# First projection over all tiles before the second, second weights late, row scaling on POOL

### What does this kernel compute?

```python
def _rmsnorm(x, g):
    xf = x.astype(jnp.float32)
    y = xf * lax.rsqrt(jnp.mean(xf * xf, axis=-1, keepdims=True) + RMS_EPS)
    return (y * g.astype(jnp.float32)).astype(x.dtype)

h = _rmsnorm(x, norm_g[l])
proj = h @ w_in[l]                    # (S, 2048) @ (2048, D_IN)
(qa, kca, vca, ksa, vsa, kwa, vwa, za, ga,
 qb, kb, vb, zb) = jnp.split(proj, offsets, axis=-1)
...
kc = _compress(_rope(_heads(kca, N_KV_A, HEAD_DIM_A)), cmp_k_pos[l], cmp_k_w1[l], cmp_k_w2[l])
vc = _compress(_heads(vca, N_KV_A, HEAD_DIM_A), cmp_v_pos[l], cmp_v_w1[l], cmp_v_w2[l])
... three attentions over qa (compressed, selected blocks, window), gated; one banded attention over qb
x = x + jnp.concatenate([y_a, y_b], axis=-1) @ w_out[l]
return _rmsnorm(x, final_g)
```

### What does the change do?

The first weights are asked for without waiting for the first tile of x. The whole first projection runs over all 16 tiles, then the whole second one. The second's weights (w1) are asked for when x tile 13 has landed, those of QA0 (w2) when w1 has landed, w1k after the first projection's last block, w1v after the second's. Scaling the rows moves from ACT to POOL. In the common list the gain multiplication of tile t+2 ("prep") now stands ahead of "xs" and "xm" of tile t+3.

```diff
+W1_AT = 13
...
 def plan_order():
     o = Order()
-    for nm in ("w0", "w1"):
-        o.add("load", nm)
-    o.add("xs", 0)
-    o.add("xm", 0)
-    o.add("prep", 0)
-    o.add("xs", 1)
-    o.add("xm", 1)
-    o.add("prep", 1)
+    o.add("load", "w0")
+    for t in range(2):
+        o.add("xs", t)
+        o.add("xm", t)
+        o.add("prep", t)
     o.add("xs", 2)
+    o.add("xm", 2)
     for t in range(NT):
+        o.dense(KC_KS_KW, t)
         if t + 2 < NT:
-            o.add("xm", t + 2)
-        o.dense(KC_KS_KW, t)
+            o.add("prep", t + 2)
         if t + 3 < NT:
             o.add("xs", t + 3)
-        if t == 5:
-            for tt in range(6):
-                o.dense(VC_VS_VW, tt)
-        elif t > 5:
-            o.dense(VC_VS_VW, t)
-        if t == 6:
-            o.add("load", "w2")
-            o.add("load", "ga")
-        if t + 2 < NT:
-            o.add("prep", t + 2)
+            o.add("xm", t + 3)
+        if t + 3 == W1_AT:
+            o.add("load", "w1")
+    o.add("load", "w2")
+    o.add("load", "ga")
     o.add("load", "w1k")
+    for t in range(NT):
+        o.dense(VC_VS_VW, t)
     o.add("load", "w1v")
...
             elif nm == "w2":
-                e.wait_ge(p.pe_pm, blk_of(KC_KS_KW, 6).n + 1)
+                e.wait_ge(p.d_w[R1], 32)
             elif nm == "w0":
-
-                e.wait_ge(p.d_x[0], 16)
+                pass
             elif nm == "w1":
 
-                e.wait_ge(p.d_x[1], 32)
+                e.wait_ge(p.d_x[W1_AT % 3], 16 * (W1_AT // 3 + 1))
...
+    def normalise(t):
+        e.wait_ge(p.dve_rstd, t + 1)
+        if t >= 2:
+            e.wait_ge(p.pe_tr, 2 * t - 2)
+        e.tensor_scalar(out=p.HB[t % 2], in0=p.XIN[t % 3], scalar1=p.RSTD[:, t:t + 1], scalar2=None, op0=ALU.mult
+                        ).then_inc(p.pool_hb, 1)
...
-    def normalise(t):
-        e.wait_ge(p.dve_rstd, t + 1)
-        if t >= 2:
-            e.wait_ge(p.pe_tr, 2 * t - 2)
-        e.mul(out=p.HB[t % 2], in_=p.XIN[t % 3], mul=p.RSTD[:, t:t + 1]).then_inc(p.act_hb, 1)
```

More of the change, by code:

```diff
@@ L642, in alloc @@
     p.pe_s, p.pe_pv, p.pe_nbt, p.pe_o = sem("pe_s"), sem("pe_pv"), sem("pe_nbt"), sem("pe_o")
-    p.act_sq, p.act_ss, p.act_hb = sem("act_sq"), sem("act_ss"), sem("act_hb")
+    p.act_sq, p.act_ss, p.pool_hb = sem("act_sq"), sem("act_ss"), sem("pool_hb")
     p.act_pm, p.act_kr, p.act_kt, p.act_hid, p.act_cmp = (sem("act_pm"), sem("act_kr"), sem("act_kt"), sem("act_hid"),
@@ L709, in sync_program @@
             if t < NT:
-                e.wait_ge(p.act_hb, t - 2)
+                e.wait_ge(p.pool_hb, t - 2)
                 e.dma_start(out=p.XIN[t % 3], in_=xv[t]).then_inc(p.d_x[t % 3], 16)
@@ L811, in load @@
             slab(space(bid), p.wb_d[bid], p.d_w[SPACE[bid]])
-    m = 0
+    def normalise(t):
[4 more added lines that the diff above has]
+                        ).then_inc(p.pool_hb, 1)
     for it in ORDER.items:
-        if it[0] == "load":
+        if it[0] == "xm":
+            normalise(it[1])
+        elif it[0] == "load":
             load(it[1])
@@ L824, in pool_program @@
         elif it[0] == "attn_a":
-            e.wait_ge(p.act_hb, NT)
+            e.wait_ge(p.pool_hb, NT)
             e.memset(p.VS[1][:, :, 128:129], 1.0).then_inc(p.pool_one, 1)
@@ L876, in prep @@
     def prep(t):
-        e.wait_ge(p.act_hb, t + 1)
+        e.wait_ge(p.pool_hb, t + 1)
         for half in range(2):
@@ L1145, in act_program @@
             squares(it[1])
-        elif kind == "xm":
-            normalise(it[1])
         elif kind == "mm" and it[3] == 16:
```

### What did one profiled run look like?

The page is one execution under the profiler, slowest core; times in us unless marked ns, Lnnn a source line. Parts: engine busy times, 40 slices in busy tenths (PEclk is TensorE's granted clock), DMA queues, the critical chain, the costliest instruction groups (busy, mean ns, idle before and its releaser), DMA issues.

```text
span 1307.0 us, 27806 instructions; the slowest of 8 cores (1287.1 to 1307.0 us)
## 1 busy us (share of the span) xinstructions
PE 1204.7 (92%) x8128; PEld 646.1 (49%) x8278; DVE 619.4 (47%) x1607; ACT 526.4 (40%) x950; POOL 234.2 (18%) x562
## 2 busy tenths in 40 slices
PE   2699999968999999898999999998999999999997
PEld 1345555535555555566555544544544444444443
DVE  1435534346654634655452265775644333434334
ACT  3656510135665555576666501535611112111121
POOL 0001000023231211433231101646600010000000
PEclk9899999979999999999999999999999999999999
DMA  7948165941113111310400155315152896443432
GB/s 164 220 138 210 49 103 111 118 75 25 28 29 62 30 26 24 81 28 20 86 18 17 18 113 97 57 35 86 28 99 41 137 177 226 181 156 134 166 124 97
DMA packets 116860, 118.79 MB, mean 91 GB/s; under 512 B 91376, under 2 KB 106096, under 8 KB 106992
## 3 DMA queue, kind: packets, MB, share of 16 engines
q1 hardware_dynamic: 105728, 80.08, 23.0%
q0 software_dynamic: 10992, 36.93, 17.1%
HBM read 118.26 MB, written 16.78 MB: 103 GB/s over the span
## 4 chain that ended last, share of the span: by engine, by line
PE 72%; DMA 13%; DVE 7%; issue 4%; ACT 2%; SPq 1%; DVEq 1%; POOL 0%; ACTq 0%; POOLq 0%
PE bk L900 24%; PE pvt L1053 16%; PE sc L900 12%; PE pvt L986 7%; PE sc L960 6%; DMA QYA<-kr 4%; DMA U<-kr 3%; PE sc L963 3%; DMA KV<-x 3%; DMA R<-w_big 1%; DMA KV<-kr 1%; PE pvt L925 1%; ACT px L1181 1%; PE pvt L1031 1%; PE pvt L882 1%
## 5 line engine op out<-in xcount | busy, mean ns | idle before, releaser
L900 PE MATMUL bk<-R,HT 128*128 128x512 bf16 (+1 forms) x1890 | 495.4, 367 | 16.5 <-DMA R<-w_big 5.8
L1181 ACT ACTIVATE px<-sc 128x512 bf16<-128x512 f32 (+4 forms) x576 | 284.2, 499 | 192.0 <-PE sc L960 86.7
L900 PEld LDWEIGHTS bk<-R,HT 128*128 128x128 bf16 x1952 | 181.9, 98 | 174.4 <-issue 32.7
L986 PE MATMUL pvt<-KV,px 128*128 128x129 bf16 x1648 | 183.9, 222 | 15.4 <-DVE U L1319 11.9
L900 PE MATMUL sc<-R,HT 128*128 128x512 bf16 x838 | 192.0, 381 | 4.4 <-DVE tb L1282 2.9
L986 PEld LDWEIGHTS pvt<-KV,px 128*128 128x128 bf16 x1648 | 132.6, 98 | 111.1 <-issue 24.2
L960 PE MATMUL sc<-QYA,KV 128*128 128x512 bf16 (+3 forms) x515 | 168.2, 327 | 4.9 <-ACT px L1181 3.8
L900 PEld LDWEIGHTS sc<-R,HT 128*128 128x128 bf16 x864 | 84.0, 98 | 101.3 <-issue 5.7
L857 POOL TENSOR_SCALAR_AFFINE_SELECT px<-px 128x128 bf16<-128x128 bf16 x256 | 78.4, 309 | 239.9 <-ACT px L1181 236.3
L1254 DVE TENSOR_TENSOR kr<-ta,tb 128x512 bf16<-128x512 f32 (+2 forms) x128 | 72.3, 575 | 44.0 <-DVE tb L1250 21.9
L1245 DVE TENSOR_TENSOR ta<-bk,rt 128x512 f32<-128x512 f32 (+2 forms) x80 | 44.6, 558 | 98.5 <-PE bk L900 91.3
(11 more groups left out here) (155 smaller groups left out, 1283.0 us busy)
## 6 DMA issues: line engine op xcount, KB each, us to landing
R<-w_big POOLq DMA_DIRECT2D x20, 1024.0 KB, 12.4
KV<-x SPq DMA_DIRECT2D x19, 1024.0 KB, 7.1
R<-x SPq DMA_DIRECT2D x8, 1024.0 KB, 4.9
out<-KV SPq DMA_DIRECT2D x8, 1024.0 KB, 3.9
out<-R SPq DMA_DIRECT2D x7, 1024.0 KB, 3.8
rt<-ropeA SPq DMA_DIRECT2D x64, 96.0 KB, 2.5
HT<-w_out POOLq DMA_DIRECT2D x6, 1024.0 KB, 13.8
QYA<-x SPq DMA_DIRECT2D x5, 1024.0 KB, 7.1
```

The source lines that it names most:

```text
L900: i = e.matmul(p.BK[b.bank][:, 0:b.w], lhsT=p.HT[:, kc, b.tt * 128:(b.tt + 1) * 128], rhs=w_[:, kc, :], start=(kc == 0), stop=(kc == 15))
L986: i = e.matmul(bank[:, (c % 2) * 256:(c % 2) * 256 + vv.shape[-1]], lhsT=px[0:rows, c * 128:(c + 1) * 128], rhs=vv, start=u.clear[half], s ...
L1181: e.activation(out=p.PX[s.f % NPX][0:rows, s.lo:s.hi], in_=p.BK[s.f % 2][0:rows, s.lo:s.hi], func=ACTF.Exp, scale=1.0 / math.sqrt(128.0)). ...
```

### How fast was the old version?

| what | value |
|---|---|
| time, median of 3 | 1312.44 us (1311.34 to 1315.47) |
| span of the profiled execution, slowest core | 1307.0 us |
| spans of the eight cores | 1287.1 to 1307.0 us |
| PE / PEld busy | 1204.7 / 646.1 us (92% / 49%) |
| DVE / ACT / POOL busy | 619.4 / 526.4 / 234.2 us |

### What was expected?

PE bounds the kernel as a whole, but the change acts where PE starves for x and weights. A query projection 6 us later minus a 2.6 us stall, about +3, plus 1 for likelier errors, gave 1316 us, range 1301 to 1331.

### Faster or slower?

Change in run time: +4.1%.

The kernel became slower: 1366.57 us, median of 4 runs (1364.87 to 1373.31), against 1312.39 us before on the same chips. The ratio is 1.0414, with a 95% interval of 1.0386 to 1.0443: 54 us more. The prediction was 1316 us, with a range of 1301 to 1331.

A forecast was written before the change was run, and what follows sets the result against it.

The forecast's parts named there:

- a loop that is passed once per tile: First projection: DVE takes tile t+3's reciprocal only after tile t+2's gain multiplication, then POOL scales before PE can transpose.
- the scaling takes 2.1 us on POOL: Row scaling inside the loop: estimated from POOL's 309 and 645 ns for 128 and 512 columns, near ACT's 2.02.
- the loop of 5.7 us: Per tile: scaling 2.1, half the transposes 0.5, two multiplications of 1.22, reciprocal 0.2, handovers 0.5 us.
- the likelier errors: Allowance of 1 us added to the sum for POOL slower than estimated or a lower PE clock in the gaps.
- a tile takes 6.1 us in the first projection: First projection: the 5.7 us loop collides with DVE's rotation, giving about 6.1 us a tile where PE needs 4.5.
- the 182 forecast: Query projection starts at about 182 us, 6 later than before, after a second projection of 16 blocks of 3.6 us.
- tile 3's reciprocal comes at 40 us: Start of the tile loop: from 40 us, tile 15's reciprocal comes at 113 and the first projection ends at 124.
- the second weights are out of the way of x's arrival: Loads: 4 MB of second weights leave the arrival of x; the second projection has no tile of x to wait for.
- the first weights land about 3 us sooner: Kernel start: first weights start some 9 us sooner but share DMA engines with x, so land at 25 us.
- a PE stall of 2.6 us at 200 us: Behind the query projection's start: with only w1v still loading, this stall goes, a gain of 2.6 us.

### Why was the prediction wrong?

The direction was right, slower, and so was the main mechanism, a loop that is passed once per tile; the size was missed by a factor of more than ten (3.6 us forecast, 54 measured). The main cause of the measured outcome is that one row scaling takes 5.44 us on POOL where it took 2.0 us on ACT, inside that loop (scaling, transposes, gain multiplication, reciprocal, scaling of the next tile), in a stage that the change left without other work for PE. With the scaling back on ACT alone, all else as changed, the kernel took 1324.4 us instead of 1366.6, and the query projection began at 191.1 us instead of 232.3 (175.8 in the kernel before). Up to that start PE was idle for 81.6 us in the changed kernel, 51.9 with the scaling on ACT and 38.6 before; it was busy for 150.6, 139.2 and 137.2 us with the same work, at a mean granted clock of 0.93, 0.97 and 0.97.

Point by point:

- That the reciprocal now waits for the gain multiplication, and that scaling, transposes, multiplications and reciprocal form a loop: right. The chain of waits of the changed kernel shows that loop tile after tile.
- That the scaling takes 2.1 us on POOL, estimated from 309 and 645 ns for 128 and 512 bf16 columns: this is the step that failed. It measured 5.44 us, the same in all 16 instances (5.43 to 5.44). I drew a line through another operation on bf16 and stretched it fourfold, to an fp32 input scaled by a number per row. Put into the loop of 5.7 us that I had summed, 5.44 instead of 2.1 gives 9.0 us a tile; 9.05 to 9.47 were measured. I had named a slower POOL among the likelier errors, but allowed 1 us for it and a lower clock of PE together, though the term comes back with every tile. The Trainium skill, GPSIMD Engine Reference, section Engine selection, calls one-input elementwise work on this engine "roughly line-rate" and two-input work about 2x slower than on the vector engine. An estimate by the first would have been about as short as mine; the 5.44 us measured for a one-input operation disagree with it, and the measurement decides.
- That a tile takes 6.1 us in the first projection: it took 9.27 on average. Over the 12 tiles from 3 to 15 that is 38 us, the bulk of the 50 us by which the start of the query projection (232.3) passed the 182 forecast. With the scaling on ACT, where it takes 2.0 us, the pitch was 6.02 us: the rest of the loop was sized well.
- That tile 3's reciprocal comes at 40 us: it came at 47.6. Two of POOL's long scalings lie in the chain ahead of it. With the scaling on ACT it was still at 44.2 on the slowest core, about where it was in the kernel before (44.7): the earlier first weights did not bring it forward. The remaining 4 to 5 us of the 50 lie behind tile 15, most of it the last scaling.
- That the second weights are out of the way of x's arrival, a wait put at nothing: wrong as well, though it did not show in the changed kernel. There POOL asked for the second weights after scaling tile 13, at 146 us, when the last tile had been asked for at 137. With the scaling on ACT the request came at 94 us and met tiles 14 and 15: from tile 13 to tile 15 it took 17.4 us, where two tiles of 6.1 make 12.2. This (5.2 us) and the later tile 3 (4.2 us) make up the 9 us by which the query projection started after the 182 forecast in that kernel. So with a scaling of 2.0 us the start would still have been missed by 9 us, although the 1324.4 us of that kernel lie inside the range that was forecast.
- That the first weights land about 3 us sooner: they landed 1.9 us sooner (the wait that they end was over at 25.9 instead of 27.8 us), while x tile 0 landed at 17.3 instead of 9.6 us and the first block started at 36.8 instead of 28.0. Neither shows at the end: with the wait of the first weights for the first tile put back the kernel took 1363.6 us instead of 1366.6, and the intervals of the two ratios to the kernel before overlap.
- That a PE stall of 2.6 us at 200 us, behind the start of the query projection, goes: it went (from 232 to 280 us PE was never idle in the changed kernel), but the time did not follow. From the start of the query projection to the end it was 1131.2 us before and 1132.9 after; where the 2.6 us went is open.

The operation alone does not explain it. Moved to POOL in the old order, with both projections alternating, it cost 11 us (1320.8 and 1321.1 us): between 80 and 180 us PE had 8 us of work per tile and was never idle. In the new order PE has some 4.5 us of work per tile, and whatever the loop takes beyond that is idle PE. Putting the scaling ahead of the gain multiplication, still on POOL, gave back 18 to 20 us (1346.8 us), not the 43 that I expected. By the timeline ACT's squares then waited behind copies that waited for PE; no run takes that wait away.

The 14 us or so that stay with the scaling on ACT are only partly accounted for. A 6 us loop against 4.5 us of work is argued from the traces. One run bears it out: with the scaling on ACT and also ahead of the gain multiplication the kernel took 1314.8 us, some 10 less, and on one core the steady pitch was 5.24 us instead of about 6. It is a single run, so its size is not shown. The second weights, asked for as tile 13 lands, made tile 14 take 17.5 us to land; asked for after tile 15, they no longer did and about 4 us came back inside the stage, but the kernel's time (1321.3 us, ratio 1.0074, 1.0044 to 1.0103, against 1.011, 1.008 to 1.014) does not separate the two. The granted clock goes with it too: in that kernel a tile took 6.65 us on the core whose clock was 0.87 from 40 to 120 us, and 5.85 us on the two at 1.00; which of the two brings about the other is not shown. How much of the 14 us each of these is stays open.

### What carries over to other kernels?

Before an operation moves to another engine, find its duration there for that very form (operation, input type, scalar per row, columns); a line through another operation was off by 2.6 times. Then ask whether it lies in a loop, and what the bottleneck engine does while the loop turns: the same 3.4 us cost 11 us in all where PE had filler work, and about 40 where the filler had been moved into a phase of its own and the gain multiplication into the loop. With the gain multiplication out of the loop and the filler still away it was about 32 (1346.8 against 1314.8 us, one run), so most of the difference to 11 goes with the filler. A slow loop also hides the next faults behind it (a weight load that collides with the last tiles, ACT's work in the wrong order), so undoing its cause gives back less than its price.

### What did the hardware show that was not expected?

- POOL's multiplication of 128x2048 fp32 by one number per row, to bf16, takes 5.44 us, with a spread of about 0.01 us in all of its 16 instances: 2.66 ns a column.
- On the slowest core of the changed kernel fourteen DVE additions with two fp32 inputs in SBUF (L1249, the last part of the rotation) started while POOL scaled. Four of them, started 2.8 to 2.9 us into the scaling, took 1.34 to 1.41 us instead of 0.69; the ten started 3.75 us into it or later kept 0.69. With the scaling on ACT all were at 0.69. Two of the fourteen in the changed kernel's timeline:

```profile
107.75 0.69 DVE L1249 TENSOR_TENSOR kr<-ta,tb 128x512 bf16<-128x512 f32 x1 [0.17 <-DVE tb L1245]
...
115.24 1.34 DVE L1249 TENSOR_TENSOR kr<-ta,tb 128x512 bf16<-128x512 f32 x1 [0.17 <-DVE tb L1245]
```

  The scalings around them began at 103.27 and 112.33 us. By the Trainium skill, GPSIMD Engine Reference, section Specifications, the engine contends with vector instructions that have two SBUF inputs; the four slow ones agree, and the others show that an overlap in time alone is not enough.
- PE ran part of the stage at the lower of its two clocks, 1.2 GHz, after some of its waits for a tile. In the changed kernel one block began 1.4 us after the end of a wait of 3.3 us, the next one 0.9 us after the end of a wait of 2.8 us, and a later one belongs to the second projection and stands behind others without a gap:

```profile
101.16 4.82 PE L903 MATMUL sc<-R,HT 128*128 128x512 bf16 x16
...
109.85 3.62 PE L903 MATMUL sc<-R,HT 128*128 128x512 bf16 x16
...
182.17 3.62 PE L903 MATMUL bk<-R,HT 128*128 128x512 bf16 x16
```

  The granted clock was 0.50 from 101.2 to 103.5 us and 1.00 from 109.9 to 113.0; over the stage it was 0.89 from 25 to 180 us and 1.00 from 180 to 232 us, where PE was never idle. By the Trainium skill, TensorE: Matmul & The Clock Gate, Part 1, "the default state is throttled, and activity releases the throttle"; these rows agree. A wait of PE can thus cost twice: the wait, and 1.2 us more in the first of the three blocks; the second shows that not every wait does.
